# S5's input coefficient is moved from the rotation tables ahead of the scan to the scanned states behind it

## The diff under test

The coefficient is taken out of the tables. The inputs are turned by the plain cosine and sine, the past's sum enters the scan without the coefficient, and the scanned states are multiplied by it before they are turned forward. For this the 13 small operations move from behind `conv(1)` to behind the last scan, the two rotations (6 products of 128x1024 and 2 copies of 128x16) go, `cmul(c[18], ...)` (6 small operations) goes, and `scaled()` (6 operations of 128x1040) comes in behind the last scan. Turning forward takes 6 operations of 128x1040 where it took 6 of 128x1024. Here is the diff's core:

```diff
@@ in front of the scan, behind conv(1)
-            tt(c[10], lr, lr, ALU.mult)
...
-            tt(c[9], c[9], c[10], ALU.mult)
-            co, si = cos_t[:, :, 1:R], sin_t[:, :, 1:R]
-            def rotation(out):
-                x, y, op = ((8, 9, ALU.add), (9, 8, ALU.subtract))[out]
-                tt(rt[out][:, :, 0:OWN], wide(c[x], OWN), co, ALU.mult)
-                tt(t_rt[:], wide(c[y], OWN), si, ALU.mult)
-                tt(rt[out][:, :, 0:OWN], rt[out][:, :, 0:OWN], t_rt[:], op)
-                cp(rt[out][:, :, OWN], c[x])
+            co, si = cos_t[:, :, 1:R + 1], sin_t[:, :, 1:R + 1]
@@ inputs(f)
-                tt(ws[0][:, w, :], A, rt[0][:, w, :], ALU.mult)
-                tt(hs[0][:, w, :], B, rt[1][:, w, :], ALU.mult)
...
+                tt(ws[0][:, w, :], A, co[:, w, :], ALU.mult)
+                tt(hs[0][:, w, :], B, si[:, w, :], ALU.mult)
...
-            rotation(0)
             v.wait_ge(s.sums_done, 1)
...
-            rotation(1)
             v.wait_ge(s.sums_exp, 4)
...
-            cmul(c[18], c[19], c[16], c[17], c[8], c[9])
@@ the scan's initial value
-                        step(v.tensor_tensor_scan(x, ..., x, c[18 + i][:, j:j + 1],
+                        step(v.tensor_tensor_scan(x, ..., x, c[16 + i][:, j:j + 1],
@@ new functions, called behind the last scan
+            def coefficients():
+                tt(c[10], lr, lr, ALU.mult)
...
+            def scaled():
+                wr, wi = wide(c[8], R), wide(c[9], R)
+                tt(hs[0][:], ws[0][:], wr, ALU.mult)
+                tt(rt[0][:], ws[1][:], wi, ALU.mult)
+                tt(hs[0][:], hs[0][:], rt[0][:], ALU.subtract)
+                tt(rt[0][:], ws[0][:], wi, ALU.mult)
+                tt(rt[1][:], ws[1][:], wr, ALU.mult)
+                tt(rt[0][:], rt[0][:], rt[1][:], ALU.add)
...
             scan(12, NST)
+            coefficients()
+            scaled()
             v.wait_ge(s.sct_done, 1)
@@ turning forward
-            unrotate(0, co, si, ALU.subtract)
-            unrotate(1, si, co, ALU.add)
+            tt(rt[1][:], hs[0][:], si, ALU.mult)
+            tt(hs[1][:], rt[0][:], co, ALU.mult)
+            tt(hs[1][:], hs[1][:], rt[1][:], ALU.add)
+            tt(ws[0][:], hs[0][:], co, ALU.mult)
+            tt(rt[1][:], rt[0][:], si, ALU.mult)
+            tt(hs[0][:], ws[0][:], rt[1][:], ALU.subtract)
```

More of the change, by code:

```diff
@@ L285, in build @@
         gwx = at("gwx", [P, 3, GW], A_U5)
-        t_rt = at("t_rt", [P, NST, OWN], A_U5 + 8192)
         T_v = at("T_v", [P, NST, 2, 32], A_U5 + 8192)
@@ L1583, in _ @@
             conv(1)
-            lr, li = lam[:, 0, :], lam[:, 1, :]
-            tt(c[10], lr, lr, ALU.mult)
[L1587 to L1597, removed]
-            tt(c[9], c[9], c[10], ALU.mult)
-            co, si = cos_t[:, :, 1:R], sin_t[:, :, 1:R]
-            def rotation(out):
-                x, y, op = ((8, 9, ALU.add), (9, 8, ALU.subtract))[out]
-                tt(rt[out][:, :, 0:OWN], wide(c[x], OWN), co, ALU.mult)
-                tt(t_rt[:], wide(c[y], OWN), si, ALU.mult)
-                tt(rt[out][:, :, 0:OWN], rt[out][:, :, 0:OWN], t_rt[:], op)
-                cp(rt[out][:, :, OWN], c[x])
+            co, si = cos_t[:, :, 1:R + 1], sin_t[:, :, 1:R + 1]
             def state(q):
@@ L1626, in inputs @@
                 A, B = (ps[:, BU_BANK[i], 0:4 * R].rearrange("p (a b) -> p a b", a=4) for i in range(2))
-                tt(ws[0][:, w, :], A, rt[0][:, w, :], ALU.mult)
-                tt(hs[0][:, w, :], B, rt[1][:, w, :], ALU.mult)
[L1629 to L1632, removed]
+                tt(ws[0][:, w, :], A, co[:, w, :], ALU.mult)
+                tt(hs[0][:, w, :], B, si[:, w, :], ALU.mult)
+                tt(ws[1][:, w, :], B, co[:, w, :], ALU.mult)
+                tt(hs[1][:, w, :], A, si[:, w, :], ALU.mult, s.bu_ev)
+                tt(ws[0][:, w, :], ws[0][:, w, :], hs[0][:, w, :], ALU.add)
+                tt(ws[1][:, w, :], ws[1][:, w, :], hs[1][:, w, :], ALU.subtract)
             def cmul(re, im, ar, ai, br, bi):
@@ L1682, in scan @@
                         x = ws[i][:, j, 0:OWN]
-                        step(v.tensor_tensor_scan(x, c[3][:, j:j + 1].to_broadcast([P, OWN]), x, c[18 + i][:, j:j + 1],
+                        step(v.tensor_tensor_scan(x, c[3][:, j:j + 1].to_broadcast([P, OWN]), x, c[16 + i][:, j:j + 1],
                                                   ALU.mult, ALU.add))
+            def coefficients():
+                lr, li = lam[:, 0, :], lam[:, 1, :]
+                tt(c[10], lr, lr, ALU.mult)
+                tt(c[11], li, li, ALU.mult)
+                tt(c[10], c[10], c[11], ALU.add)
+                step(v.reciprocal(c[10], c[10]))
+                ts(c[11], c[4], -1.0, None, ALU.add)
+                tt(c[8], c[11], lr, ALU.mult)
+                tt(c[12], c[5], li, ALU.mult)
+                tt(c[8], c[8], c[12], ALU.add)
+                tt(c[8], c[8], c[10], ALU.mult)
+                tt(c[9], c[5], lr, ALU.mult)
+                tt(c[12], c[11], li, ALU.mult)
+                tt(c[9], c[9], c[12], ALU.subtract)
+                tt(c[9], c[9], c[10], ALU.mult)
+            def scaled():
[6 more added lines that the diff above has]
+                tt(rt[0][:], rt[0][:], rt[1][:], ALU.add)
             scan(0, 2)
@@ L1729, in _ @@
             ts(cp_[1][:].rearrange("p a b -> p (a b)"), cp_[1][:].rearrange("p a b -> p (a b)"), -1.0)
[L1730 to L1739, removed]
-            unrotate(0, co, si, ALU.subtract)
-            unrotate(1, si, co, ALU.add)
+            tt(rt[1][:], hs[0][:], si, ALU.mult)
[4 more added lines that the diff above has]
+            tt(hs[0][:], ws[0][:], rt[1][:], ALU.subtract)
+            for i in range(2):
+                tt(hs[i][:, :, OWN], hs[i][:, :, OWN], c[22 + i], ALU.add)
+                cp(s5o[:, i, :, :], hs[i][:, :, OWN - 1:R], s.hs_rdy if i else None)
             v.wait_ge(s.row5_in, 16)
```

## The computation

```python
abar = jnp.exp(lam * delta)
bbar = ((abar - 1.0) / lam)[..., None] * lax.complex(p['s5_b_re'], p['s5_b_im'])
bu = jnp.einsum('gnk,btgk->btgn', bbar, ug)
a_pow, hs = lax.associative_scan(_lin_combine, (jnp.broadcast_to(abar, bu.shape), bu), axis=1)
hs = hs + a_pow * lax.complex(h0_re, h0_im)[:, None]
y = jnp.real(jnp.einsum('gkn,btgn->btgk', cmat, hs)).reshape(b, t, S5_WIDTH) + p['s5_d'] * u
```

## Where the time went without the edit

| | |
|---|---|
| time, median of 3 runs (lowest, highest) | 1034.72 us (1033.94, 1035.1) |
| the profiled execution's own time | 1025.72 us |
| its span, slowest core (core 6) | 1023.9 us |
| spans of the 8 cores | 1010.8 to 1023.9 us |
| busy: PE, DVE, ACT, POOL | 938.0, 738.3, 524.0, 82.7 us |
| chain that ended last: PE, DVE, DMA | 61%, 17%, 15% of the span |

### Profiler output for the unedited kernel

The page is one execution under the profiler, slowest core; times in us unless marked ns, Lnnn a source line. Parts: engine busy times, 40 slices in busy tenths (PEclk is TensorE's granted clock), DMA queues, the critical chain, the costliest instruction groups (busy, mean ns, idle before and its releaser), DMA issues.

```text
span 1023.9 us, 11737 instructions; the slowest of 8 cores (1010.8 to 1023.9 us)
## 1 busy us (share of the span) xinstructions
PE 938.0 (92%) x4451; PEld 592.7 (58%) x4451; DVE 738.3 (72%) x943; ACT 524.0 (51%) x610; POOL 82.7 (8%) x67
## 2 busy tenths in 40 slices
PE   4999869889989899999997999999999999999996
PEld 4998869533433255577774555555555555555443
DVE  4976999864220399693487998887888796867776
ACT  6546311010120276573275777675776575757664
POOL 5434420102010000000000000000000000000000
PEclk9998979899999899998888999999999999999998
DMA  9523311699899999994199999999999999999993
GB/s 275 191 90 124 124 42 42 219 280 273 239 297 338 315 316 345 315 323 137 53 328 330 350 336 345 343 340 333 346 342 322 346 348 334 339 344 336 333 345 137
DMA packets 40512, 279.41 MB, mean 273 GB/s; under 512 B 5030, under 2 KB 5238, under 8 KB 7942
## 3 DMA queue, kind: packets, MB, share of 16 engines
q1 hardware_dynamic: 37752, 267.06, 77.7%
q0 software_dynamic: 2272, 10.79, 3.4%
q10 hardware_dynamic: 432, 0.81, 0.3%
HBM read 276.86 MB, written 1.77 MB: 272 GB/s over the span
## 4 chain that ended last, share of the span: by engine, by line
PE 61%; DVE 17%; DMA 15%; issue 3%; ACT 2%; POOL 0%; SPq 0%; DVEq 0%; ACTq 0%; POOLq 0%
PE ps L931 60%; DMA ring<-in_w 15%; DVE ring_l L1799 4%; DVE cvo L1456 2%; DVE T_v L1447 1%; DVE s5r L1619 1%; ACT hi_tail L693 1%; ACT nat L693 1%; DVE s5c L1447 1%; DVE raw L1447 1%; DVE cvo L1453 0%; DVE rt_im L1447 0%; PE ps L1274 0%; DVE e_im L1447 0%; DVE s5c L1459 0%
## 5 line engine op out<-in xcount | busy, mean ns | idle before, releaser
L693 ACT ACTIVATE hi_tail<-ring 128x1024 fp32r<-128x1024 f32 x384 | 394.1, 1056 | 241.3 <-DMA ring<-in_w 163.0
L1799 DVE TENSOR_TENSOR ring_l<-ring,hi_tail 128x1024 fp32r<-128x1024 f32 x384 | 450.6, 1220 | 89.2 <-ACT hi_tail L693 87.2
L931 PE MATMUL ps<-hi_tail,ta_h 128*65 128x512 f32 x320 | 127.6, 399 | 10.6 <-DVE ring_l L1799 10.6
L931 PE MATMUL ps<-hi_tail,ta_l 128*65 128x512 f32 x320 | 125.9, 393 | 0.0
L931 PE MATMUL ps<-ring_l,ta_h 128*65 128x512 f32 x320 | 125.8, 393 | 0.0
L931 PE MATMUL ps<-hi_tail,hid_h 128*65 128x512 f32 x256 | 102.0, 398 | 4.6 <-DVE ring_l L1799 4.3
L931 PE MATMUL ps<-hi_tail,hid_l 128*65 128x512 f32 x256 | 100.6, 393 | 0.0
L931 PE MATMUL ps<-ring_l,hid_h 128*65 128x512 f32 x256 | 100.5, 393 | 0.0
L931 PE MATMUL ps<-x_h,hi_in 128*128 128x264 f32 (+1 forms) x304 | 67.1, 299 | 13.2 <-POOL ring_l L608 13.2
L931 PE MATMUL ps<-ring,xo 128*80 128x512 f32 x160 | 72.1, 602 | 2.8 <-DMA ring<-in_w 2.8
L931 PEld LDWEIGHTS ps<-hi_tail,ta_h 128*65 128x65 f32 x320 | 43.4, 136 | 45.7 <-DVE ring_l L1799 17.1
(11 more groups left out here) (346 smaller groups left out, 1147.9 us busy)
## 6 DMA issues: line engine op xcount, KB each, us to landing
ring<-in_w SPq DMA_DIRECT2D x237, 1024.0 KB, 15.5
x_t<-in_x_t SPq DMA_DIRECT2D x8, 528.0 KB, 14.8
ring<-in_mem_n SPq DMA_DIRECT2D x4, 1024.0 KB, 6.4
ring<-in_w_mem SPq DMA_DIRECT2D x4, 1024.0 KB, 17.3
mem_t<-in_mem_t POOLq DMA_DIRECT2D x1, 2048.0 KB, 24.9
ring<-in_cache_kt SPq DMA_DIRECT2D x2, 1024.0 KB, 9.3
ring<-in_cache_v SPq DMA_DIRECT2D x2, 1024.0 KB, 8.2
ring<-in_w SPq DMA_DIRECT2D x2, 512.0 KB, 9.6
```

The lines of the kernel that those rows point to most:

```text
L693: act.activation(out, in_, func, **kw).then_inc(sm, 1)
L931: return pe.matmul(bank_ap, lhsT, rhs, start=start, stop=stop, skip_group_check=share)
L1799: v.tensor_tensor(ring_l[sl][:, w], ring[sl][:, w], hi_tail[i % HB_TAIL][:].bitcast(F32), ALU.subtract).then_inc(s.lo_v, 1)
```

## Measured

New time over old: 0.9907, so faster.

The changed kernel took 1026.11 us (median of 5 runs, 1024.74 to 1028.87) against 1034.72 us for the kernel before (median of 5, 1033.11 to 1038.76; the three runs of the table above and two more): a ratio of 0.9907, interval 0.988 to 0.9933, so 8.6 us less. The forecast was 1024.2 us, with a gain of 10.5 us.

A forecast was written before the change was run, and what follows sets the result against it. VectorE was taken to bound the tile blocks, TensorE and weight loads from own block 0 on. Early gain 11.6 less 1.1 for splits, late cost 0: 1034.72 - 10.5 = 1024.2 us; range 1020.0 to 1031.5 us.

The forecast's parts named there:

- The early part, VectorE's side: From the decay sums to state(0): with coefficient and rotations gone, state(0) begins at 118.6 instead of 130.27 us, 11.6 us earlier.
- The further splits: Four more GpSimd splits after state(0) may block VectorE operations: 1.1 us taken off the gain, bounds 0 and 8.4 us.
- at most 1 us: Sign in the changed profile: TensorE's idle time ahead of s5_state(1), 8.81 us before, shrinks to no more than this.
- which takes about 2 us: Sign in the changed profile: s5_state(1) on TensorE takes about 2 us, where it took 3.78 us behind the long idle time.
- The wait at `s5_inputs(1)`: TensorE's wait of 3.12 us at 182.04 us stays, as VectorE's work between there and s5_inputs(0) is unchanged.
- The late part: Behind the last scan: 10.2 us of added VectorE work, mostly covered by 7.89 us idle ahead of dec, costs 0.
- no split runs there: Reason for charging 0 for slowed products behind the last scan; at 3.27 us per product, 3.3 us would be lost.
- The whole rest moves by 10.5 us: From own block 0 on, loads follow TensorE's use of slots, so everything behind comes 10.5 us earlier.
- A gain cut to 5 us: Rival: splits lie on VectorE's two-SBUF-input products in conv(2) to conv(5) and state; gain 5.3 us, 1029.4 us; chance 0.20.
- a gain lost behind the mixer: Rival: the weight-load stream runs at its limit, so an earlier TensorE only waits longer; 1034.7 us; chance 0.07.
- a slower clock for TensorE: Rival: granted clock stays at 0.50 for TensorE's matmuls of 137 to 182 us; 21.3 us more, 1045.5 us; chance 0.06.

The follow-up runs named there:

- The late part alone: Kernel before, with the small operations and six products added behind the last scan, their result unused: ratio 0.9997 to the kernel before.
- the late products three times: Changed kernel with scaled() called three times, 12 more products of 1.24 us behind the last scan: ratio 0.9984 to the kernel before.

## Looking back

### Why the forecast came out

**The early part, VectorE's side: right.** From the end of the decay sums to `state(0)` the forecast had 3.7 us (114.9 to 118.6); core 3 has 3.6 us (114.70 + 2.67 = 117.4 to 121.00). `state(0)` came 11.7 us forward where 11.6 us stood in the sum, with the blocked subtraction as foreseen, and that it is the split which blocks it is shown by the run with one operand from PSUM.

**The further splits: the size was right, the place was not.** The forecast took off 1.1 us for meetings with splits, as half of one such loss, and the runs lost 1.0 us from `state(0)` to the first input. That the size fits is luck: a core lost 1.6 us or more at a sum, or hardly anything. In the first execution, on five of the eight cores the split from 123 us lay on the first `s5v` sum (1.79 to 1.82 us instead of 0.17), and there TensorE waited 1.70 to 1.72 us ahead of `s5_state(1)`; the forecast said at most 1 us. On the other three the split missed it, and TensorE didn't wait. Core 4 is one:

```profile
125.87 1.95 PE L930 MATMUL ps<-u5p,e_n 112*128 112x128 f32 x16
```

There `s5_state(1)` took 1.95 us, as the forecast had it; on the five it took 2.5 to 3.4 us. So "at most 1 us" and "which takes about 2 us" missed on five cores.

**The wait at `s5_inputs(1)`: right.** 3.11 us after (core 3), 3.12 us before.

**The late part: its price right, a reason for it wrong.** The late part alone, at 0.9997, shows that it costs nothing. From the last scan to `dec` stand 10.5 us where the sum had 10.2. `dec` came 3.1 us later against the first scan (26.9 to 30.0 us behind it), where 2.3 to 2.4 us were forecast, as VectorE's idle time there in the kernel before was 5.2 to 10.6 us by the core, 7.6 us in the mean, and not everywhere the 7.89 us of core 6. On core 3 the room left is 12.6 us for `dec` (225.35 to 237.91 us) and 11.5 us for `hs` (236.13 to 247.62 us).

But core 3 is a kind case. Over the 8 cores of both executions of the changed kernel the room is 9.5 to 14.6 us for `dec` and only 5.4 to 13.5 us for `hs`. The prediction took 0 for slowed products, as "no split runs there". No split does, but other work of GpSimd can: its products for the short convolution (`gwx`). In the kernel before all of GpSimd's work there began 3.0 us after `hs` was done, on all 8 cores of both executions. In the changed kernel, where VectorE comes later, it began 2.7 to 5.1 us before that on 6 of these 16, and the way from `dec` to `hs` took 12.7 to 13.8 us there instead of 10.8. The worst is core 2 of the second execution, VectorE and GpSimd:

```profile
233.63 2.34 DVE L1446 TENSOR_TENSOR hs_re<-w_re,rt_im 128x1040 f32<-128x1040 f32 x1
234.94 4.92 POOL L641 TENSOR_TENSOR gwx<-g_sc,scw 83x512 f32<-83x512 f32 x3
...
237.39 1.14 DVE L1446 TENSOR_TENSOR hs_im<-hs_im,s5c 128x16 f32<-128x16 f32 x1
```

The room covered this too, so the price stayed 0. With the late products three times it no longer did.

**"The whole rest moves by 10.5 us": a little less came, and the cause is open.** From the first scan (10.6 us) to the mixer's end (9.7 us) 0.9 us were lost, less than the 1.3 us by which two executions of one kernel differ there. If the loss is real, this step had it wrong, and a candidate is a TensorE that comes earlier to loads that come no earlier. The waits for weight loads in the own blocks were 1.9 and 2.7 us a core in the two executions of before and 2.5 and 2.7 us in those of after, which is no clear difference. The mean granted clock from 190 to 250 us was 0.996 and 0.984, which is 0.7 us in 60. The lower clock stands behind such a wait, as at 214.84 us above, where eight matmuls took 5.36 us instead of 3.66. This is read from four profiles; no run tested it by itself.

**The rivals.** A gain cut to 5 us, a gain lost behind the mixer and a slower clock for TensorE are all excluded as the whole story: the mixer's end moved by 9.7 us, the first `h` sum behind it by 9.3 us, and the 22 us that were feared at 0.50 ran at 1.00. Against the second of these the prediction had only loads from 136 to 162 us, and behind the mixer the stream does run at its limit (a share of 0.99 to 1.00). The gain outlived that, as the medians show: the rest is as long as before to within the spread of its executions (731.8 against 729.6 us in the mean) and only begins earlier.

### What to carry to other kernels

Work is cheap where its engine waits and dear where others wait for it: taking VectorE's work out of the place where TensorE waited brought `state(0)` 11.7 us and the mixer's end 9.7 us forward, and 10.5 us of work in the other place cost nothing that can be measured. Of the 2 us between, 1.0 us went in meetings with GpSimd's splits. When work moves against an engine that keeps its own time, ask what it will newly overlap with there: a row of before can't show it. Before two profiles are compared by their spans, compare each with the median of its own runs, and go by the position of single operations, counted from one that both have. Measure the room that is left by spending it on purpose: it differs from core to core, and runs out earlier than a subtraction of two rows says.

### What the runs showed of the hardware

- Two executions of one program differed by 11 us in span, 10.8 us of it behind the mixer; there a window of 280 us, with the DMA engines busy for 0.99 to 1.00 of the time, moved 340 GB/s in one and 337 in the other.
- A VectorE subtraction of 64x8 with two SBUF operands took 2.00 us beside GpSimd's split and 0.16 us without one beside it; with one operand in PSUM it took 0.16 us inside the split too.
- Freeing it moved the meeting to other operations: to six taps on five cores (3.10 to 5.12 us) and to a sum of `s5v` on the other three (1.2 to 1.3 us, against 0.17 us when nothing is in its way).
- Waits of TensorE as short as 1.7 to 2 us were followed by a lower granted clock on some cores (0.59 over 4 us behind 1.72 us on core 3) and not on others, with the same program: behind 2.04 us on core 6 of the changed kernel the next eight matmuls took 3.66 us, behind 1.95 us on core 3 they took 5.36.
